# Decode softmax exponentials behind the last u pair, decode values two v pairs later, decode outputs transposed in two groups

**Profiler page.** One profiled execution on the slowest core, in us unless ns is written; L12 is line 12 of the kernel. 1 busy time (PEld: TensorE's weight loads), 2 busy tenths in 40 slices (PEclk: granted clock), 3 DMA queues, 4 the chain that ended last, 5 costly groups with the idle time before them and its releaser, 6 DMA issues.

```text
span 773.6 us, 10057 instructions; the slowest of 8 cores (766.2 to 773.6 us)
## 1 busy us (share of the span) xinstructions
PE 727.8 (94%) x3604; PEld 473.7 (61%) x3604; DVE 550.8 (71%) x596; ACT 470.2 (61%) x597; POOL 172.8 (22%) x165
## 2 busy tenths in 40 slices
PE   4989999999969999999699999999999999999895
PEld 3667786777746767675455565665656556665452
DVE  4843338433463126778888999999898988999686
ACT  6812127533372123567687777777878777787664
POOL 0003208132105100000023431505133240505040
PEclk9999999999989999999899999999999999999998
DMA  8935537679767999789999999999999999999991
GB/s 259 292 115 145 176 112 218 216 247 334 231 208 223 329 330 304 240 235 324 331 328 325 326 326 325 326 319 341 323 332 327 329 325 328 329 328 315 336 328 58
DMA packets 59288, 215.43 MB, mean 278 GB/s; under 512 B 7069, under 2 KB 7069, under 8 KB 58902
## 3 DMA queue, kind: packets, MB, share of 16 engines
q1 hardware_dynamic: 53704, 194.49, 78.0%
q0 software_dynamic: 5392, 20.29, 8.2%
q10 hardware_dynamic: 144, 0.02, 0.0%
HBM read 213.43 MB, written 1.34 MB: 278 GB/s over the span
## 4 chain that ended last, share of the span: by engine, by line
PE 72%; DMA 8%; issue 8%; DVE 5%; ACT 2%; DVEq 2%; SPq 1%; POOLq 1%; ACTq 1%; POOL 0%
PE ps L516 21%; PE ps L518 21%; PE ps L517 21%; DVE w_lo L1081 3%; DMA region_a<-xT 3%; DMA h_reg<-pairs 3%; DMA region_k<-pairs 3%; PE ps L549 2%; ACT w_hi L828 1%; PE ps L607 1%; PE ps L638 1%; PE ps L679 1%; PE ps L747 1%; PE ps L760 1%; PE ps L782 1%
## 5 line engine op out<-in xcount | busy, mean ns | idle before, releaser
L1081 DVE TENSOR_TENSOR w_lo<-w_raw,w_hi 128x1024 fp32r<-128x1024 f32 x140 | 176.6, 1276 | 154.6 <-ACT w_hi L828 151.4
L828 ACT ACTIVATE w_hi<-w_raw 128x1024 fp32r<-128x1024 f32 x140 | 146.8, 1057 | 164.0 <-PE ps L518 140.3
L516 PE MATMUL ps<-w_hi,hT 128*128 128x512 f32 (+1 forms) x320 | 130.6, 408 | 21.9 <-DVE w_lo L1081 11.7
L516 PE MATMUL ps<-w_hi,h_hi 128*70 128x512 f32 x352 | 140.7, 400 | 7.9 <-DVE w_lo L1081 7.6
L518 PE MATMUL ps<-w_hi,h_lo 128*70 128x512 f32 x352 | 139.6, 397 | 0.0
L517 PE MATMUL ps<-w_lo,h_hi 128*70 128x512 f32 x352 | 139.2, 395 | 0.0
L518 PE MATMUL ps<-w_hi,hT 128*128 128x512 f32 (+1 forms) x320 | 127.8, 399 | 0.0
L517 PE MATMUL ps<-w_lo,hT 128*128 128x512 f32 (+1 forms) x320 | 127.8, 399 | 0.0
L1081 DVE TENSOR_TENSOR w_lo<-h_reg,w_hi 128x1024 fp32r<-128x1024 f32 x84 | 105.7, 1277 | 9.0 <-ACT w_hi L828 6.5
L828 ACT ACTIVATE w_hi<-h_reg 128x1024 fp32r<-128x1024 f32 x84 | 88.2, 1059 | 21.5 <-PE ps L518 19.2
L516 PEld LDWEIGHTS ps<-w_hi,hT 128*128 128x128 f32 (+1 forms) x320 | 58.8, 184 | 47.9 <-issue 17.9
(11 more groups left out here) (205 smaller groups left out, 876.2 us busy)
## 6 DMA issues: line engine op xcount, KB each, us to landing
w_raw<-pairs SPq DMA_DIRECT2D x140, 512.0 KB
h_reg<-pairs SPq DMA_DIRECT2D x84, 512.0 KB, 18.6
region_a<-pairs SPq DMA_DIRECT2D x64, 512.0 KB, 18.7
region_k<-pairs SPq DMA_DIRECT2D x40, 512.0 KB, 18.6
region_v<-pairs SPq DMA_DIRECT2D x32, 512.0 KB, 18.3
region_a<-xT SPq DMA_DIRECT2D x8, 516.0 KB, 15.0
wp<-w_pool POOLq DMA_DIRECT2D x1, 1024.0 KB, 8.5
cst<-consts SPq DMA_DIRECT2D x1, 807.0 KB, 22.8
```

Of the source, the lines that this page charges most:

```text
L516: pe.matmul(out, hi, w[0], start=first, stop=False)
L828: act.activation(w_hi[:, s % RING], slot, ACT.Copy).then_inc(hi_ready, 1)
L1081: dve.tensor_tensor(w_lo[:, s % RING], raw(s), w_hi[:, s % RING].bitcast(F32), ALU.subtract).then_inc(lo_ready, 1)
```

**Old kernel.**

| what | value |
|---|---|
| time, median of 3 runs | 775.98 us (775.41 to 793.52) |
| profiled execution, its own time | 775.46 us |
| its span, slowest core (5) | 773.6 us |
| spans of the 8 cores | 766.2 to 773.6 us |
| PE, DVE, ACT busy | 94%, 71%, 61% of the span |
| DMA moved | 215.43 MB, mean 278 GB/s |

**Reference program.**

```python
h = rmsnorm(x, g_mix_pre); proj = h @ w_in            # u (pooling), q, k, v; 1024 columns each
# decode: 2048 past keys in 16 pages of 128, blocks of 256, the best 3 blocks of each query
s = concat([q . k_past * scale  (only in the chosen blocks),  q . k_new * scale])
p = softmax(s);  attn = p_past @ v_past + p_new @ v_new
mix = concat([pooled, attn]) @ w_out;  x = x + rmsnorm(mix)
f = gelu(conv3(h @ w_gate)) * (h @ w_up) @ w_down;  x = x + rmsnorm(f)
```

**Change tried.** ACT's exponentials of the decode softmax move from step (7,3) to (7,7), with DVE's sums; the transposes of the probabilities and their copies from (7,7) to (5,1). The four groups of decode values move from (5,0), (5,1), (5,3), (5,4) to (5,2), (5,3), (5,5), (5,6), the copies of `o_dec` from (5,5) to (5,7). The page slots of the weights join after (5,5) and `("a", 0)` after (5,6). The load of `w_pool` goes ahead of the gathers. The scores of head 1 and their mask go behind the first mix pair, with other PSUM banks. The decode outputs are transposed in two groups of eight products (first all `o_dec`, then all `v_new`) instead of pair by pair.

```diff
-VALUES_AT = {(5, 0): 0, (5, 1): 1, (5, 3): 2, (5, 4): 3}
+VALUES_AT = {(5, 2): 0, (5, 3): 1, (5, 5): 2, (5, 6): 3}
...
-        plan(("s", 0), 5)
-        plan(("s", 1), 6)
-        work = ["oT_dec"]
+        plan(("s", 0), 7)
+        work = [("s", 1), "oT_dec"]
...
-        joins |= {("page", i): AT[5, 3] + 1 for i in range(QUAD)}
+        joins |= {("page", i): AT[5, 5] + 1 for i in range(QUAD)}
...
-        joins |= {("a", 0): AT[5, 4] + 1, ("a", 3): AT[5, 4] + 1.2, ("a", 1): P_MIX + 1, ("a", 2): P_MIX + 1}
+        joins |= {("a", 0): AT[5, 6] + 1, ("a", 3): AT[5, 4] + 1.2, ("a", 1): P_MIX + 1, ("a", 2): P_MIX + 1}
...
# TensorE
                 for h in range(NH):
-                    pe.matmul(out[:, h * HC:(h + 1) * HC], o_dec[:, h * P:(h + 1) * P], stack, start=True, stop=False)
-                    mm = pe.matmul(out[:, h * HC:(h + 1) * HC], v_new[:, h * P:(h + 1) * P], pT_new[:, :], start=False, stop=True)
+                    pe.matmul(out[:, h * HC:(h + 1) * HC], o_dec[:, h * P:(h + 1) * P], stack, start=h == 0, stop=False)
+                for h in range(NH):
+                    mm = pe.matmul(out[:, h * HC:(h + 1) * HC], v_new[:, h * P:(h + 1) * P], pT_new[:, :], start=False,
+                                   stop=h == NH - 1)
...
-                if (c, i) == (7, 7):
+                if (c, i) == (5, 1):
                     transpose_decode_probs()
...
                     prompt_scores(0)
-                    prompt_scores(1)
...
                 if h == 0:
+                    prompt_scores(1)
                     transpose_decode_outputs()
...
# ScalarE (DVE the same with its own half: decode_sums, pT_new, o_dec b; mask_head(1) behind the loop)
                     if c == 5:
+                        src = result(act, ("o_dec", 0))
+                        act.activation(o_dec[:, 0:NB], src, ACT.Copy).then_inc(free(("o_dec", 0)), 1)
+                        act.drain().then_inc(o_dec_a, 1)
                         evict_new(5)
...
-                if (c, i) == (7, 3):
+                if (c, i) == (7, 7):
                     decode_exponentials()
-                if (c, i) == (7, 7):
+                if (c, i) == (5, 1):
                     copy_decode_probs()
...
-                if (c, i) == (5, 5):
-                    src = result(act, ("o_dec", 0))
...
# GpSimd
+            pool.wait_ge(pair_used, AT[5, 0] + 1)
+            pool.dma_start(wp[:, :, :], w_pool).then_inc(wp_in, 16)
             pool.wait_ge(*complete["pT_dec"])
             pool.wait_ge(*complete["pT_new"])
             gather(QUADS + 1)
             pool.wait_ge(quad_used, QUADS + 1)
-            pool.dma_start(wp[:, :, :], w_pool).then_inc(wp_in, 16)
```

More of the change, by code:

```diff
@@ L966, in _ @@
                     split_pool_hi(i // 2 - 1)
-                if (c, i) == (5, 5):
-                    src = result(act, ("o_dec", 0))
-                    act.activation(o_dec[:, 0:NB], src, ACT.Copy).then_inc(free(("o_dec", 0)), 1)
-                    act.drain().then_inc(o_dec_a, 1)
                 if (c, i) == (5, 6):
@@ L1241, in _ @@
                 if (c, i) == (5, 7):
+                    src = result(dve, ("o_dec", 1))
+                    dve.tensor_copy(o_dec[:, NB:2 * NB], src).then_inc(free(("o_dec", 1)), 1)
+                    dve.drain().then_inc(o_dec_b, 1)
                     evict_new(5)
@@ L1275, in _ @@
                     split_pool_lo(i // 2 - 1)
[L1276 to L1279, removed]
                 if (c, i) == (5, 6):
                     mask_head(0)
-                    mask_head(1)
+            mask_head(1)
             dve.wait_ge(dec_hi, 1)
```

**Estimate beforehand.** The prediction took TensorE as bound by the weight split where the change acts, and the end as bound by the weight stream. Removing 7.2 us of stall and about 1 us of low clock gave 776 - 8 = 768 us, range 762.0 to 774.0.

**Outcome.** Run time went down by 1.4%.

The changed kernel takes 764.94 us (median of 5 runs) against 775.98 us (5 runs): the ratio is 0.9864, 95% interval 0.9847 to 0.9882, so 1.4% or some 10.5 us faster. In some executions the cores of one die run at a lower clock throughout (two of the five before, one of the five after): the ratios, and the times that the experiments give, leave these out. The spans of the profiled execution run from 756.4 to 763.1 us by core.

What follows compares the result with a forecast made beforehand.

Steps and rivals of the forecast that it cites:

- TensorE's stall of 7.2 us is hidden whole: Between 200 and 240 us, at the u pairs: TensorE's waits for weight splits vanish behind four split v pairs, 7.2 us off.
- About 1 us for the lower clock behind the idle time: Matmuls from 220 to 240 us, behind the idle time, ran at a lower granted clock: about 1 us off, an estimate.
- The end is that of the weight stream, not of TensorE: Last stretch: ACT waits for weights to land, so the stream sets the end; its unbroken point comes 8 us earlier.
- Gathers and slots that come later cost some 5 us of transfer, and the idle time of the stream absorbs them: Gathers and page slots about two v pairs later lose some 5 us; 7 us idle transfer from 320 to 340 us absorb it.
- The grouping counts as nothing: At the decode output transposes: doing them in groups was counted as no gain.
- the sum of 8 us: Whole kernel: 7.2 us of stall and about 1 us of lower clock, taken off 776 us.

**Why the prediction was right in its range and partly wrong in its reasons.**

The prediction had 768 us, in a range of 762 to 774, and the kernel takes 764.94 us, with a ratio of 0.9864 (0.9847 to 0.9882). The main cause is the one it named first: the exponentials of the decode softmax no longer keep ACT from splitting weights while TensorE runs the short u pairs. With the exponentials (and DVE's sums) alone put back to step (7,3) the changed kernel took 772.1 us, against 765.35 us for the changed kernel on the same chip (measured with 8 of 264 weight loads cut short, which alters no engine's work): 6.8 us of the gain. The second cause, 3.4 us, is the grouping of the output transposes: pair by pair again, the changed kernel took 768.75 us. The two differences make 10.2 us, where the changed kernel stands 9.4 us from the kernel before (774.8 us on that chip), so the other edits together cost about 1 us or nothing. The exponentials were not moved alone on the kernel before.

Point by point:

- **TensorE's stall of 7.2 us is hidden whole.** Too much. The four v pairs were to be split already when the exponentials begin; ACT has rounded them by then, but DVE makes their `w_lo` only from 226.1 to 230.7 us (core 5), and TensorE's first v pair waits 2.5 us for the first. In all TensorE waits for splits 3.6 us on core 5 and 3.7 us on core 2 after the change. ACT is no longer in the way, but DVE is: the softmax statistics hold it from 209 to 218 us, and the evictions of the v results and of `v_new` come before its next splits. TensorE's first v pair begins 6.0 us sooner after the score copies (18.6 us instead of 24.6), and 2 us of that are given back, as the transposes of the probabilities no longer lie in time that TensorE would wait (1.3 us) and a wait for `v_new` comes (0.7 us). The quickest cores so save 4 us between the score copies and the output transposes, 90.0 to 86.0 us.
- **About 1 us for the lower clock behind the idle time.** Mis-sized in both directions. It depends on how far the stretch at 1.2 GHz reaches. On a core with the shortest one (6.8 us) it costs nothing: with the silence filled by 26 extra matmuls, whose result nothing reads, the clock stayed at 1.00 on six cores, and the part took the same 90.0 us. On the cores with the longest (13.7 us) it costs 3.2 us, 93.2 instead of 90.0, as that one lasts into the v pairs. The time is that of the slowest core, and after the change no core is low for over 3.4 us there; such a stretch still costs 1.5 us, 87.5 instead of 86.0. The Trainium skill, in "TensorE: Matmul & The Clock Gate", Part 1, says that the throttled state is the default and activity releases it; the traces agree in direction, 1.00 with the silence filled and 0.50 without.
- **The end is that of the weight stream, not of TensorE.** This is the step that failed. In the profile of the kernel before the cores wait for weights at the end, and their feed-forward part took 379 to 386 us; but that execution had a stream of 327 GB/s. With 3.67 MB taken off the stream the kernel before took 775.0 us, its ratio 1.0008 (0.998 to 1.0036), and the same slots and order, with only the output transposes regrouped, gave 333 GB/s in another execution, where that part took 378 us, TensorE's own pace. Two limits lay within 1 us of each other: 562.0 us from the scores to the end for the last core of the profile, which was short of weights, and 561.1 us, with the short loads, for a core long at the low clock. The profile showed the first alone. In it the stream cost some 4 us, by an estimate: its core with the longest low stretch took 561.8 us, with 380.4 us in the feed-forward part and 25.9 us behind it, and would have taken 558 us with the 378.3 and 24.5 us that these parts have in the other kernels. The rows read were right; that they stood for all executions was the error.
- **Gathers and slots that come later cost some 5 us of transfer, and the idle time of the stream absorbs them.** Right, and the loss was smaller than estimated. The DMA share from 240 to 260 us fell most on core 2, from 0.99 to 0.83, which is 3.2 us of transfer; on core 5 it fell from 0.97 to 0.91, 1.2 us. At the first mix result both kernels have moved 85 to 86 MB on each core.
- **The grouping counts as nothing.** Wrong. It is worth 3.4 us. The products themselves take 4.0 us instead of 5.4. On the slowest cores the part from these transposes to the mix result was 62.1 us in groups and 64.9 pair by pair, with 10.2 and 13.7 us at the low clock; at equal low stretches it is 1.5 us shorter in groups, and that the grouping also shortens the low stretch is not shown for certain, as both orders have cores with short and with long ones.

That the sum of 8 us came near is in part luck, as its errors cancel: 3.6 us too much for the stall, against too little for the slow cores' clock and nothing for the grouping. What exactly decides whether a core's low stretch is short or long was not tried; the same kernel has both on different cores in one execution. Nor were the move of head 1's scores and the early load of `w_pool` tried alone.

**What to carry to other kernels.**

Put a long block of a helper engine where TensorE has its longest stock of ready work, here behind four pairs of 24 matmuls instead of four of mostly 6, and look at what else holds the engine behind it (here DVE), as that is what remains. When the time is that of the slowest core, cut every core's trace at the same marks before naming a bound: in one profile the last core may be short of weights and in the next low in clock, and only the run that takes one of them away tells which counts. Count small products by the time they hold TensorE, and look at the clock of what follows them. When a stall is to be removed, look at what had been lying in it for free: here the transposes of the probabilities.

**What the runs showed of the hardware.**

- The rate of the weight stream differs between executions of the same loads with the DMA share at 1.00: 327 GB/s in one profile of the kernel before and 333 with only the output transposes regrouped (core 5, 370 to 690 us).
- The same silence of TensorE gave a stretch at 1.2 GHz of 6.8 us on some cores and 13.7 us on others of one execution. The shorter one cost nothing, since DVE set the pace in it; the longer one cost 3.2 us. With the silence filled two cores had a late stretch of only 3.4 us, and it cost 1.5 us.
- 16 small products (32 matmuls in the trace) in two groups of eight took 4.0 us and pair by pair 5.4 us; where the clock was at 0.50 a product of two matmuls took 0.63 us instead of 0.40.
